# Masked value copies of a gated linear recurrence: formed on ScalarE instead of VectorE

## The diff under test

ACT forms the masked copies, beside the chain of states on DVE. It needs eight instructions for a block, one per chunk and all four heads at once: a copy (`Identity`) of the block's 256 values with the mask's column `c` as a scale per partition. ACT signals `vx_ready`, empties the next projection, and waits on a new semaphore, `vx_read`, before it overwrites the copies. DVE signals `vx_read` when both product banks of a block are full. DVE drains once ahead of the loop. The lines below the new ones shift: L1743 has no successor on DVE, L1754 becomes L1764, and the copies on ACT are L1434.

```diff
@@ -456,6 +456,7 @@
         rec_ready = sem("rec_operands_ready")
         kdn_ready = sem("kdn_ready")
         vx_ready = sem("vx_ready")
+        vx_read = sem("vx_read_by_the_state_products")
         att_ready = sem("att_ready")
         states_ready = sem("states_ready")
         fin_ready = sem("fin_ready")
@@ -1420,10 +1421,22 @@
                     f(L, L, ACT.Exp)
                     f(small[:, 0:48], small[:, 0:48], ACT.Exp)
                     tell(exps_ready)
-                    for i in range(1, LATE):
+                    for i in range(1, 4):
                         projected(late + i)
                         if r == 1 and i == 1:
                             tell(pooled_in)
+                    for i, t in enumerate(((0, 1, 2), (0, 2, 1))[r]):
+                        if i > 0:
+                            act.wait_ge(vx_read, 1).then_inc(vx_read, -1)
+                        elif l == 0 and r == 0:
+                            act.wait_ge(con_in, 16)
+                        for c in range(TC):
+                            f(VX[:, :, HD * c:HD * c + HD], nat[:, t, 0:4 * HD].rearrange("p (h v) -> p h v", v=HD),
+                              ACT.Identity, scale=c_("chunk")[:, c:c + 1])
+                        tell(vx_ready)
+                        projected(late + 4 + i)
+                    act.wait_ge(vx_read, 1).then_inc(vx_read, -1)
+                    projected(late + 7)
                 tell(proj_done)
                 warm(ACT.Sqrt)
                 act.wait_ge(fin_ready, 1).then_inc(fin_ready, -1)
@@ -1738,15 +1751,12 @@
                             vec.memset(S[:, :, row, :], 0.0)
                         else:
                             vec.tensor_copy(S[:, :, row, :], s0[:, 2 * r:2 * r + 2, :])
+                    settle()
                     for t in ((0, 1, 2), (0, 2, 1))[r]:
-                        for h in range(4):
-                            vec.tensor_tensor(VX[:, h, :].rearrange("p (c v) -> p c v", v=HD),
-                                              nat[:, t, 64 * h:64 * h + 64].unsqueeze(1).to_broadcast([P, TC, HD]),
-                                              c_("chunk").unsqueeze(2).to_broadcast([P, TC, HD]), ALU.mult)
-                        tell(vx_ready)
                         b0, b1 = v.next(), v.next()
                         dve.wait_ge(vfull[b0], 1).then_inc(vfull[b0], -1)
                         dve.wait_ge(vfull[b1], 1).then_inc(vfull[b1], -1)
+                        dve.sem_inc(vx_read, 1)
                         order = range(TC) if r == 0 else range(TC - 1, -1, -1)
                         for c in order:
                             row = TC * t + c + (t > 0)
```

## The program it belongs to

```
cum  = cumsum(logf) within the chunk;  last = cum at its end
ds   = einsum('bnshk,bnshv->bnhkv', k * exp(last - cum), v)      # one 64x64 product per chunk and head
s'   = exp(last)[..., None] * s + ds                             # the chain of states over the chunks
o    = o_intra + einsum('bnthk,nbhkv->bnthv', q * exp(cum), s_start)
```

## Where the time went without the edit

| | |
|---|---|
| median of 3 runs | 1812.58 us (1811.56 to 1821.68) |
| the profiled execution's own time | 1810.8 us |
| its span, first to last instruction | 1809.0 us |
| mean granted clock of TensorE | 0.961 |
| busy: PE, DVE, ACT, POOL | 90%, 31%, 22%, 12% of the span |
| the forward scans' products (layer 0, layer 1) start at | 107.6 us, 1001.9 us |
| the backward scans' products start at | 171.8 us, 1065.7 us |

### Profiler output for the unedited kernel

One profiled execution on the slowest core, in us unless ns is written; L12 is line 12 of the kernel. 1 busy time (PEld: TensorE's weight loads), 2 busy tenths in 40 slices (PEclk: granted clock), 3 DMA queues, 4 the chain that ended last, 5 costly groups with the idle time before them and its releaser, 6 DMA issues. The chain is left out here.

```text
span 1809.0 us, 26198 instructions
## 1 busy us (share of the span) xinstructions
PE 1634.2 (90%) x9008; PEld 1020.0 (56%) x9008; DVE 552.5 (31%) x1357; ACT 389.4 (22%) x847; POOL 221.0 (12%) x182
## 2 busy tenths in 40 slices
PE   6989999999999897898889889899999989888887
PEld 3655555655676454455466546566558555445445
DVE  2157654411124111111132666542111421111113
ACT  3122224510122111111132022363001311111110
POOL 0003010000001132232100032000000012222220
PEclk8999999999998998999899999999999899989998
DMA  9512134553326799999982023325132379999993
GB/s 363 204 41 93 25 109 164 188 174 111 139 108 255 280 379 391 343 381 392 366 298 82 24 93 70 129 93 198 47 140 93 118 290 348 385 377 347 384 382 125
DMA packets 166112, 385.81 MB, mean 213 GB/s; under 512 B 21020, under 2 KB 58908, under 8 KB 165536
## 3 DMA queue, kind: packets, MB, share of 16 engines
q1 hardware_dynamic: 140976, 340.28, 50.8%
q0 software_dynamic: 16992, 24.96, 5.8%
q10 hardware_dynamic: 8016, 18.90, 2.8%
HBM read 372.27 MB, written 31.98 MB: 223 GB/s over the span
## 5 line engine op out<-in xcount | busy, mean ns | idle before, releaser
L783 PE MATMUL ab<-hT,slot 128*128 128x384 f32 x1344 | 452.3, 492 | 10.2 <-PEq L811 6.2
L783 PE MATMUL vb<-slot,arena 128*64 128x256 f32 x2560 | 313.5, 400 | 70.9 <-PEq L833 70.9
L783 PEld LDWEIGHTS ab<-hT,slot 128*128 128x128 f32 x1344 | 255.8, 192 | 193.6 <-issue 25.3
L783 PEld LDWEIGHTS vb<-slot,arena 128*64 128x64 f32 x2560 | 208.6, 144 | 157.9 <-issue 95.2
L685 POOL DMA_INDIRECT expert_sums<-arena,sum_index x72 | 112.9, 1568 | 375.5 <-POOLq L684 182.7
L2080 DVE SCALAR_TENSOR_TENSOR arena<-vb,unit_gate,arena 128x128 f32<-128x128 f32 x80 | 28.1, 351 | 410.4 <-DVEq L2079 403.3
L783 PE MATMUL vb<-arena 64*32 64x128 f32 (+3 forms) x888 | 108.3, 411 | 37.3 <-PEq L792 20.3
L783 PE MATMUL ab<-slot,hT 128*128 128x384 f32 (+1 forms) x384 | 119.9, 468 | 0.0
L783 PE MATMUL vb<-nat,arena 128*64 128x512 f32 (+1 forms) x480 | 110.6, 536 | 2.9 <-PEq L847 1.5
L817 PEld LDWEIGHTS ab<-con,arena 128*128 128x128 f32 x532 | 60.1, 145 | 86.5 <-issue 85.3
L1523 ACT ACTIVATE arena<-vb 128x128 f32<-128x128 f32 x92 | 25.5, 278 | 369.6 <-ACTq L1522 365.9
(11 more groups left out here) (266 smaller groups left out, 1514.8 us busy)
## 6 DMA issues: line engine op xcount, KB each, us to landing
slot<-in_w_up SPq DMA_DIRECT2D x64, 2048.0 KB
slot<-in_w_mod SPq DMA_DIRECT2D x24, 2048.0 KB
slot<-in_w_mgate SPq DMA_DIRECT2D x32, 1024.0 KB
nat<-in_w_down SPq DMA_DIRECT2D x32, 1024.0 KB
slot<-in_w_in SPq DMA_DIRECT2D x10, 2048.0 KB
arena<-in_w_down SPq DMA_DIRECT2D x16, 1024.0 KB
hT<-in_w_down SPq DMA_DIRECT2D x16, 1024.0 KB
slot<-in_w_out SPq DMA_DIRECT2D x4, 2048.0 KB
```

What stands on the lines that cost most here:

```text
L783: i = nc.tensor.matmul(out, lhsT, rhs, start=start, stop=stop, skip_group_check=True)
```

## Expected

PE, busy 90% of the span, was taken as the bound, so only its pauses could be won. 20.3 - 0.15 - 0.4 + 6.6 = 26.3 us, from 1812.58 to 1786 us; range 1780 to 1798.

## Measured

Change in run time: -1.5%.

The changed kernel took 1786.31 us in the median (1776.48 to 1789.53, 4 runs) against 1812.07 for the kernel before on the same chips; the ratio is 0.985 with a 95% interval of 0.982 to 0.987. A second time, beside two experiments, it took 1783.99 against 1808.49, ratio 0.986, interval 0.983 to 0.989. The gain is 25.8 and 24.5 us; 26.3 was forecast.

What follows compares the result with a forecast made beforehand.

Steps and rivals of the forecast that it cites:

- The pauses: PE's waits in front of the 12 groups of state products, 20.3 us in all; nearly all to go.
- The price of a copy: One scaled copy of 256 elements on ACT: taken as 0.39 us, so 3.2 us for a group of 8.
- Neither bound: Limits for one ACT copy: 0.28 us from a plain copy, about 1.2 us if each piece costs an instruction.
- The first groups: First product group of each scan: no pause left, except 0.15 us of 0.51 in layer 1, direction 0.
- What is late next: Behind a scan's third group: a new wait of 0.15 to 0.2 us in both direction 0 scans, 0.4 us.
- The clock: One piece at 1.2 GHz in each scan, put down to the pauses; 4 x 1.64 = 6.6 us come back.
- The rival that leaned on the Trainium skill: In the scans, the slow clock pieces have another cause and stay: gain 19.8 us, about 1793 us; chance 0.14.
- Downstream: Everything behind a scan moves up with it; the rival, time given back there, 1812 us, had chance 0.07.
- The slow rival: Copies slow on ACT make the kernel slower than before, 1854 us at 1.2 us a copy; chance 0.05.
- a formula: PE's pauses over the 12 groups sum to 96s - 53.8, s being the time from one copy to the next.
- The number: Median time of the whole kernel: 1786 us, own range 1781 to 1791, chance 0.74.

## Looking back

### Why the prediction was right

*The pauses.* The 20.3 us are gone to the last tenth; the 12 groups of products have no pause in front of them. The step that was read from the trace holds, and the experiments with the copies moved on either engine show it as the cause: chain plus copies was longer than the filler, and chain beside copies is not.

*The price of a copy.* Taken as 0.39 us from the Identity with a bias; a group of 8 took 3.29 to 3.30 us, so 0.40 each. The four pieces of 64 that a copy writes cost nothing more: in the run with each copy twice the second copy writes one piece of 256 and takes the same 0.49 us. Neither bound was needed, and the 3.2 us that the prediction estimated for a group against VectorE's 2.50 came out as 3.30. One copy by itself took 0.491 to 0.509 us. The Trainium skill (ScalarE: Activation LUTs, What ACT_TABLE_LOAD costs) gives 186 ns and 0.833 ns an element, and 93 ns for an operand per partition; the estimate from it is 0.49 us for 256 elements, and the trace agrees.

*The first groups.* 0.15 us was to be left in layer 1 forwards, since the evacuation ahead of it came late; after, it came 0.3 us earlier against the transposes, and nothing was left. The delay is no accident of one execution: the evacuation starts 0.59 us after the transposes start in the traces of the kernel before, of the run with the copies ahead on VectorE and of the one with useless matmuls, and 0.29 us in all six traces of the changed kernel and what was made from it. Why it is gone stays open; the prediction carried it over, and was 0.15 us off by it.

*What is late next.* 0.4 us were expected at the wait for the states in the forward scans; 0.18 came in layer 0 forwards and 0.17 in layer 1 backwards. Right in size, and wrong in one of the places.

*The clock.* 6.6 us were expected back. The scans are at full clock and shorter by 27.2 us, which leaves 6.9 beside the pauses. The prediction worked the loss out from one scan; in the kernel before, products and filler of the other three slow pieces are

```profile
181.27 3.30 PE L783 MATMUL vb<-arena 128*64 128x512 f32 x8 [2.14 <-PEq L792]
184.50 5.71 PE L783 MATMUL ab<-slot,hT 128*128 128x384 f32 x16
...
1020.94 3.29 PE L783 MATMUL vb<-arena 128*64 128x512 f32 x8 [2.29 <-PEq L792]
1024.16 5.72 PE L783 MATMUL ab<-slot,hT 128*128 128x384 f32 x16
...
1075.10 2.84 PE L783 MATMUL vb<-arena 128*64 128x512 f32 x8 [2.14 <-PEq L792]
1077.87 6.17 PE L783 MATMUL ab<-slot,hT 128*128 128x384 f32 x16
```

against 1.94 and 5.43, so each of the four lost the same 1.64 us, 6.6 in all. The run with useless matmuls shows the pauses as the cause. The rival that leaned on the Trainium skill (TensorE: Matmul & The Clock Gate, HAM oscillation) is out: in this kernel pauses shorter than those that section speaks of were enough, and the measurement decides.

*Downstream.* The profiled span is shorter by 21.3 us where the scans are by 27.2; the other 5.9 us were lost elsewhere in that execution, 1.7 of them ahead of the first scan, where nothing was changed (its transposes begin at 104.52 and not 102.78). The medians of both comparisons are 24.5 to 25.8 us apart, so next to nothing was given back. The second trace of the changed kernel bears this out: its scans take 107.8 us again. From the second scan's first scores to the third scan it needs 798.3 us, where the first trace needed 799.4 and the kernel before 797.6, and from the last scan's first scores to the end 711.4, 718.6 and 716.2. What was not tried is where single executions lose or win such amounts.

*The slow rival* had its border at 0.77 us a copy, worked out with a formula. The run with each copy twice, 0.80 us for each, tests it: 23 us by the formula, 23.2 measured, and the time is that of the kernel before.

*The number.* All terms of the sum but the 0.15 us held one by one. That the median came within 0.3 us of the forecast is luck beyond that: its four runs lie 13 us apart.

### What to carry to other kernels

A step that stands behind a serial chain on the same engine can be worth more by being moved than by being made faster; here 2.5 us on the quicker engine cost more than 3.3 us on the slower one, and on that quicker engine most of the gain was to be had by putting the step ahead of the chain. Work out the cover first: the time from when the operand's place is free to when the product is wanted, less the handovers. Up to there the step is free, and beyond it it costs in full. The clock can come on top: with each copy twice it fell behind the two pauses of 3.09 us, and not behind the ten shorter ones.

### What was not expected of the hardware

In scans of the same shape, all falls of PE's clock stood behind pauses of 2.14 us or more, and no pause of 1.4 to 1.9 us brought one; but not every longer pause did. Before, every scan had one slow piece, though not behind every pause; with copies behind the chain on ACT, one of 3.05 us brought none; with each copy twice, six pauses in the two backward scans left the clock at 1.00. By stretches, layer 0 backwards and layer 1 backwards of that run:

```profile
170.80:203.80 33.00, 27.96 (x95) 14.16 (x95) 13.52 (x54) 21.32 (x52) 9.19 (x10) 1.00 0.19 64
...
1064.70:1097.70 33.00, 27.91 (x95) 14.12 (x94) 12.96 (x54) 21.34 (x53) 9.59 (x10) 1.00 0.20 64
```

Here pauses of 1.37 to 1.88 us cost their own length and no more. Which of the longer ones cost a slow piece too, their length alone does not tell.

The masked multiplications on DVE, 2.50 us a group, took 4.03 and 4.51 us in the two groups that stood beside GpSimd's pooling when they were made ahead of the chain, and 4.83 and 4.70 in the kernel before. Two of GpSimd's own instructions took longer beside them, where most others of the same lines took 0.89 and 1.03 us:

```profile
168.72 1.17 POOL L707 TENSOR_TENSOR yT<-yT,con 64x400 f32<-64x400 f32 x1
170.04 1.30 POOL L709 TENSOR_TENSOR uT<-yT,uT 64x400 f32<-64x400 f32 x1
```

The copies on ACT took 3.29 and 3.30 us beside the pooling, as elsewhere. The chain on DVE was not held up: its 192 instructions took 272 to 283 ns each in the changed kernel. That GpSimd is the cause is argued from this coincidence in time; no run left the pooling out.
